# Moving the bonus products into the scan, tiling the low-rank products by columns, and taking three weight splits out of the expert stage

**Profiler page.** One profiled execution on the slowest core, in us unless ns is written; L12 is line 12 of the kernel. 1 busy time (PEld: TensorE's weight loads), 2 busy tenths in 40 slices (PEclk: granted clock), 3 DMA queues, 4 the chain that ended last, 5 costly groups with the idle time before them and its releaser, 6 DMA issues.

```text
span 666.5 us, 15287 instructions
## 1 busy us (share of the span) xinstructions
PE 594.4 (89%) x6749; PEld 391.6 (59%) x6749; DVE 358.3 (54%) x547; ACT 253.5 (38%) x348; POOL 95.8 (14%) x128
## 2 busy tenths in 40 slices
PE   4899979989998879999999469999998989999983
PEld 4775848868877768523332129998766763343321
DVE  4894997833476595613334075567753462342326
ACT  5464552443253334411211146456762352121113
POOL 6970054040033030000000000002212000000000
PEclk9999999999999989899999968999998999999988
DMA  9961533300000118999999960543400799999991
GB/s 309 277 225 45 177 122 131 104 4 5 4 4 4 66 52 317 411 407 409 409 409 409 400 220 3 189 149 137 144 15 1 260 399 409 409 407 408 409 390 68
DMA packets 48648, 145.24 MB, mean 218 GB/s; under 512 B 4808, under 2 KB 4976, under 8 KB 48576
## 3 DMA queue, kind: packets, MB, share of 16 engines
q1 hardware_dynamic: 47696, 142.28, 56.5%
q0 software_dynamic: 880, 1.91, 1.1%
HBM read 143.11 MB, written 1.05 MB: 216 GB/s over the span
## 4 chain that ended last, share of the span: by engine, by line
PE 70%; DVE 12%; DMA 5%; issue 4%; SPq 4%; ACT 4%; DVEq 0%; ACTq 0%
PE ps L2398 13%; PE ps L1861 7%; PE ps L1863 7%; PE ps L1862 7%; PE ps L2414 7%; DVE w_lo L1173 3%; DMA load<-in_moe_w_up_dram 2%; PE ps L2358 2%; PE ps L1904 2%; DMA w_ring<-in_w_kv_dram 2%; PE ps L2016 2%; PE ps L2431 2%; PE ps L2250 2%; PE ps L2023 2%; PE ps L2009 2%
## 5 line engine op out<-in xcount | busy, mean ns | idle before, releaser
L1173 DVE TENSOR_TENSOR w_lo<-w_ring,w_hi 128x2048 fp32r<-128x2048 f32 x32 | 75.7, 2369 | 32.8 <-ACT w_hi L711 21.9
L2398 PE MATMUL ps<-load,xe 128*32 128x512 f32 x768 | 88.2, 604 | 3.7 <-DMA load<-in_moe_w_up_dram 3.7
L711 ACT ACTIVATE w_hi<-w_ring 128x2048 fp32r<-128x2048 f32 x32 | 60.9, 1909 | 65.3 <-PE ps L1863 30.6
L1861 PE MATMUL ps<-w_hi,xa_hi 128*128 128x512 f32 x128 | 52.7, 412 | 13.1 <-issue 5.2
L2398 PEld LDWEIGHTS ps<-load,xe 128*32 128x32 f32 x768 | 23.5, 111 | 57.3 <-issue 49.3
L682 POOL TENSOR_TENSOR att<-att,causal 128x256 f32<-128x256 f32 x16 | 14.9, 950 | 255.0 <-ACT att L1109 255.0
L1862 PE MATMUL ps<-w_lo,xa_hi 128*128 128x512 f32 x128 | 51.5, 402 | 0.0
L1863 PE MATMUL ps<-w_hi,xa_lo 128*128 128x512 f32 x128 | 51.3, 401 | 0.0
L2414 PE MATMUL ps<-load,hs 128*32 128x512 f32 x384 | 45.3, 614 | 4.3 <-DMA load<-in_moe_w_down_dram 3.2
L1351 DVE SCALAR_TENSOR_TENSOR hact_s<-silu_s,slot_gates,ps 128x256 f32<-128x256 f32 x16 | 7.7, 480 | 69.3 <-ACT silu_s L822 34.9
L822 ACT ACTIVATE silu_s<-ps,slot_gates 128x256 f32<-128x256 f32 x16 | 7.6, 472 | 92.0 <-issue 73.3
(11 more groups left out here) (359 smaller groups left out, 1242.8 us busy)
## 6 DMA issues: line engine op xcount, KB each, us to landing
load<-in_moe_w_gate_dram SPq DMA_DIRECT2D x48, 512.0 KB, 14.8
load<-in_moe_w_up_dram SPq DMA_DIRECT2D x48, 512.0 KB, 15.0
load<-in_moe_w_down_dram SPq DMA_DIRECT2D x48, 512.0 KB, 15.1
w_ring<-in_rw_w_rkv_dram SPq DMA_DIRECT2D x24, 512.0 KB, 6.7
w_ring<-in_moe_w_gate_dram SPq DMA_DIRECT2D x16, 512.0 KB, 14.9
w_ring<-in_moe_w_up_dram SPq DMA_DIRECT2D x16, 512.0 KB, 15.0
w_ring<-in_moe_w_down_dram SPq DMA_DIRECT2D x16, 512.0 KB, 13.4
w_ring<-in_w_kv_dram SPq DMA_DIRECT2D x16, 512.0 KB, 5.1
```

The lines of the kernel that those rows point to most:

```text
L711: nc.scalar.activation(whi[n % HI][:, :, :], w_ring[n % RING][:, :, :], ACT.Copy).then_inc(hi_ready, 1)
L1173: nc.vector.tensor_tensor(wlo[n % LO][:, :, :], w_ring[n % RING][:, :, :], whi[n % HI][:, :, :].bitcast(f32), ALU.subtract).then_inc(lo_re ...
L1861: nc.tensor.matmul(dst, xh, wh, start=start, stop=False)
L2398: m = nc.tensor.matmul(PS[o, 4, :].rearrange("p (a f) -> p a f", a=2), xe[:, b, c0 + o.start:c0 + o.stop], w[c][:, i, :, :], start=b == 0, ...
```

**Starting point.**

| | us |
|---|---|
| three timed runs | 671.21, 671.25, 671.53; median 671.25 |
| the profiled execution | 668.22 |
| its span, first to last instruction | 666.5 |
| PE busy in the span | 594.4 (89%) |
| DVE busy | 358.3 (54%) |
| ACT busy | 253.5 (38%) |
| POOL busy | 95.8 (14%) |
| mean granted clock of PE, as a share of full speed | 0.97 |

**Computes.**

```python
for l in range(DEPTH):                       # DEPTH = 2
    hn = rmsnorm(h, norm_mix[l])
    if l == 0: h = h + rwkv7_time_mix(hn, ...)
    else:      h = h + stick_breaking_attention(hn @ sb_w_q, k_shared, v_shared) @ sb_w_out
    h = h + hier_moe(rmsnorm(h, norm_ffn[l]), ...)      # 16 experts, 2 per token
    if l == 0: k_shared, v_shared = rmsnorm(h, norm_kv) @ w_kv
return rmsnorm(h, norm_final)
```

```python
w = -softplus(-(w0 + tanh(xw @ w1) @ w2)) - 0.5        # rank 64
a = sigmoid(a0 + (xa @ a1) @ a2)                       # rank 64
g = sigmoid(xg @ g1) @ g2                              # rank 160
kk = normalize(k * k_k);  k = k * (1 + (a - 1) * k_a);  decay = exp(-exp(w))
y = wkv7_scan(r, decay, k, v, -kk, kk * a)
y = groupnorm(y) * lnx_w + lnx_b + sum(r * k * r_k) * v      # the last term is the bonus
return (y * g) @ w_out
```

**Change tried.** It has three parts, and some moves that follow from them.

1. **Low-rank products.** The eight w and the eight a products alternate, w in PE's columns 0 to 63 and PSUM partitions 0 to 63, a in 64 to 127. The last 32 columns of g are made in four column tiles of 32, each with two of the eight blocks; ACT copies the four partial sums (`g_parts`), and one product with `add_tiles` adds them, between the second factors of w.
2. **Bonus.** POOL multiplies r by k after the decays have been applied to both (they cancel), into `rk_sum`, in the first half of the scan behind its first masks (`key_sums`). DVE's sums are `key_bonus(0)`, behind the last level of the first half's inverses, and `key_bonus(1)`, behind that half's last state. `rk_row` has a place of its own (the arena grows by 4 KB a partition), and is loaded behind `ka_row`, ahead of pieces 4 to 11. The third exponential of each half gets a buffer `e2`, so that ACT doesn't wait for DVE in between. DVE's `split_lo(12)` moves into the scan too, behind the copy of `XT[1]`. In the r and v stretch DVE's splits of pieces 8 and 9 both come ahead of the k and a changes.
3. **Attention's first splits.** `next_dense` is gone. ACT splits pieces 16 and 17 ahead of the attention's norm and piece 18 behind it; DVE splits 16 ahead of the norm and 17 between its two gains.

The core of the diff:

```diff
-        rk_row = rplace("rk_row", [P, C], 96)
+        rk_row = rplace("rk_row", [P, C], 112.5)
+        e2 = rplace("e2", [P, NT, HALF], 92)
+        rk_sum = rplace("rk_sum", [P, NT, HALF], 26)
...
                 sp.dma_start(ka_row[:, :], ...).then_inc(rw["rows_loaded"], 16)
-                for n in range(4, 9):
-                    dense(n)
-                sp.wait_ge(rw["lora2"], 2)
                 sp.dma_start(rk_row[:, :], ...
-                             ).then_inc(rw["late_loaded"], 16)
-                for n in range(9, 12):
+                             ).then_inc(rw["rows_loaded"], 16)
+                for n in range(4, 12):
                     dense(n)
...
-                sp.wait_ge(rw["rk"], 2)
+                sp.wait_ge(rw["lora2"], 2)
                 sp.wait_ge(piece_used, 12)
...
-                for a in range(2):
+                def key_sums(a):
-                    pool.wait_ge(rw["r"], a + 1)
-                    pool.wait_ge(rw["kmod"], a + 1)
+                    pool.wait_ge(rw["decay_used"], 3 * a + 2)
...
                 to_mask(0)
+                key_sums(0)
+                key_sums(1)
                 bonus_rows(0, 0)
...
                 for p in range(NP):
-                    if p == NP - 1:
-                        next_dense(k, 0)
-                        next_dense(k, 1)
...
+                nc.scalar.activation(g_parts[:, :], PS[:, 7, 0:T], ACT.Copy).then_inc(rw["z"], 1)
                 nc.scalar.activation(zg[:, :], PS[:, 6, 0:T], ACT.Sigmoid).then_inc(rw["z"], 1)
-                nc.scalar.activation(zg2[:, :], PS[0:LG - P, 7, 0:T], ACT.Sigmoid).then_inc(rw["z"], 1)
+                act.wait_ge(rw["lora1"], 4)
+                nc.scalar.activation(zg2[:, :], PS[0:LG - P, 7, T:2 * T], ACT.Sigmoid).then_inc(rw["z"], 1)
...
+                for m in range(HI - 1):
+                    split_hi(nb + m)
                 norm(norms["attn"])
+                split_hi(nb + HI - 1)
...
+                    if a == 0:
+                        key_bonus(0)
                     dve.wait_ge(rw["xf_psum"], 4 * a + 2)
                     nc.vector.tensor_copy(XT[1][:, :, :]...)
+                    if a == 0:
+                        split_next(10)
...
+                split_lo(nb)
+                norm(norms["attn"], lambda: split_lo(nb + 1))
...
+                for b in range(NC):
+                    for i in range(2):
+                        o = slice(i * LW, (i + 1) * LW)
+                        mm = nc.tensor.matmul(PS[o, 4 + i, 0:T], lora1[:, b, o], mixed_[1 + i][:, b, :],
+                                              start=b == 0, stop=b == NC - 1)
+                for b in range(NC):
+                    mm = nc.tensor.matmul(PS[b % 4 * LT:(b % 4 + 1) * LT, 7, 0:T], lora1[:, b, 2 * LW + P:2 * LW + LG],
+                                          mixed_[3][:, b, :], start=b < 4, stop=b >= 4)
...
+                        if i + j == 0:
+                            pe.wait_ge(rw["masks"], 1)
+                            pe.wait_ge(rw["z"], 3)
+                            nc.tensor.matmul(PS[0:LG - P, 7, T:2 * T], add_tiles[:, :], g_parts[:, :],
+                                             start=True, stop=True).then_inc(rw["lora1"], 1)
```

105 lines of the change are left out of this document (44 added, 61 removed).

**Effect.** Change in run time: -3.2%.

| | before | after |
|---|---|---|
| median | 671.23 us (4 runs, 671.02 to 671.53) | 649.01 us (4 runs: 645.03, 645.42, 652.61, 654.07) |
| ratio | | 0.9681, 95% interval 0.9625 to 0.9737 |
| profiled execution | 668.22 us, span 666.5 | 645.42 us, span 643.7 |
| its mean granted clock | 0.970 | 0.985 |

The kernel is 3.2% faster. The forecast was 647.8 with a range from 645.0 to 652.0. The profiled executions differ by 22.8 us, where the sum said 23.45. But the four times of the changed kernel don't agree as those of the kernel before do: two lie at 645 with a clock of 0.985, two at 653 with 0.975.

The account below looks back on a forecast made before the run. PE, with 70% of the chain, was taken to bound the kernel, through its waits and its own work. 5.4 + 5.55 - 0.5 + 13.3 - 0.3 = 23.45 us off 671.25 gave 647.8, range 645.0 to 652.0.

Parts of the forecast that it names:

- Low-rank products, 5.4: In the rwkv stage, pairing w and a and tiling g's last columns was to shorten PE's chain by 5.4 us.
- The choice between 3.6 and 7.1 for the pairs: Low-rank products: the 16 of w and a were to take 3.6 us, two at once, against 7.1, nothing at once.
- The r and v stretch, 5.55: Rwkv stage: PE's waits for pieces 8 and 9 (4.2 us) and 1.35 us of low clock were to go.
- The scan, -0.5: Scan's first half: the moved bonus and split 12 were to cost 0.5 us beside POOL, bounds 0 and 4.5.
- The end of `moe0`, 13.3: End of `moe0`: without the two splits, the last rows were to be added at 386.7 instead of 400.0, 13.3 us gained.
- What takes the splits' place, -0.3: Ahead of the attention's norm: the moved splits on ACT and DVE were to cost 0.3 us, bounds 0 and 1.3.
- the idle time of 2.78 stays: End of `moe0`: PE's idle time of 2.78 us was to remain, argued against PE gaining more.
- a new wait ahead of the keys: Rival, attention's start: engines leave the expert branch late, so the keys start 2 to 3 us late, 650 to 651; chance 0.12.
- Pairs not at once: Rival, low-rank products: pairs of 64 columns don't run at once, costing 3.5 us, 651.3; chance 0.06.
- The scan pays: Rival, scan: DVE's new operations delay PE, at the bound of 4.5 us or 2, giving 649.3 to 651.8; chance 0.12.
- The clock falls in the scan: Rival, scan: new gaps lower PE's clock over 28.5 us, giving 676.3, slower than before; chance 0.03.
- PE gains more as its clock stays up: Rival, attention's transposes and nearby work: they take 1.5 to 3 us less, giving 645 to 646.5; chance 0.13.

**Why the prediction was right, and where it was lucky.**

**Low-rank products, 5.4.** Measured: block 8.25 (8.3 forecast), adding product 0.55 (0.45), r pieces start 5.49 us earlier, of which 0.22 were there before the block. So 5.3. For the two more changes of the tile form I had set 0.1; nothing beyond it shows. The choice between 3.6 and 7.1 for the pairs was right, and the exchange of loops shows why: 3.60 needs the turns.

**The r and v stretch, 5.55.** From the r pieces to the scan's transposes 11.62 - 5.49 = 6.1 us were won. Both waits are gone, and with them the stretch at clock 0.50. That the terms add up is shown by the parts alone. But the loss by the clock is a matter of the execution: in a second profile of the changed kernel it came back at 111, and the transposes stand at 114.16. That the first profile has none there was luck: nine of the eleven profiles with the new order have one.

**The scan, -0.5.** 0.3 in the first profile, 0.9 in the third, both at full clock in the scan. At the place that I priced, the contention costs nothing: I had the split at 3.24 us, it takes 2.72. What makes the rest is open. It is POOL that pays: its two operations beside the split take 4.54 us instead of 2.50. The Trainium skill ("SBUF — State Buffer", section "SBUF: two separate sides") says that whichever starts first has the shared ports for a whole instruction and the other blocks. The trace agrees: the first operation runs its 1.27 us from 149.56, the split issued at 150.26 takes 0.44 us longer than alone, and the second operation takes 3.32 us and ends 1.13 us behind the split. So it was held up for 2.05 us, most of the split's length.

**The end of `moe0`, 13.3.** Measured 13.3, in two profiles. Reading the end of `moe1` as the model was exact.

**What takes the splits' place, -0.3.** This step failed. I looked for it on ACT and DVE, and there it is as forecast: ACT's table is loaded at 376.9, DVE's split is done by 377.6. PE is late, by 2.66 us. The sentence "the idle time of 2.78 stays" was the mistake. The earlier trace rows showed the 2.78 with the DMA engines nearly idle; I moved the end of `moe0` 13 us forward, into loads, and asked of them only whether the weights would be in time. I had listed the last down weights and pieces 16 and 17, but not the loads of pieces 18 and 19 behind them. The trace of the kernel before has them (busy time, PEclk, DMA share, GB/s as above):

```profile
388.00:392.00 4.00, 4.00 (x18) 1.70 (x22) 3.40 (x6) 2.18 (x2) 0.00 (x0) 0.50 1.02 380
```

The DMA engines are full there until 392, and by my own shift PE's last product would end at 398.1 - 13.3 = 384.8. What the runs showed in place of "stays" is an idle time of 5.46 us, and 2.78 again with these loads held back. The rival of a new wait ahead of the keys, 2 to 3 us, had the right size, though it put the delay on the engines that split.

**Behind that.** From the attention's transposes to the end it was another 0.9 us less, all within `moe1`. The change has hardly won it: the three kernels with one part each have it as well, and the profile of the kernel before has a wait of 2.18 us for up weights in `moe1`, where the others have 1.5 at most. It is luck of the one execution that I counted from.

**The median.** Profile against profile, the sum was off by 0.6 us: 23.45 against 22.8, with the missed idle time (2.66, for which only the 0.3 of the splits were set aside) made up in part by 0.6 in the r and v stretch, 0.2 in the scan, 0.2 from an earlier start and 0.9 in `moe1`. The step from profile to median was weaker than it looks. I added 3.0 us because the kernel before had them. The changed kernel's profile fell among its fastest executions, 3.6 us below the first median, so that this difference came out near mine by luck. Over its 15 runs the median is 650.9 us, and one of three medians, 652.51, lies above my range. Had I known that its PE is bound at the places where the clock may fall, I would have set the range wider and higher.

**The rivals.** Pairs not at once: refuted. The scan pays: 4.5 and 2 us are refuted, under 1 us is what the two profiles at full clock show. The clock falls in the scan: the low stretches lie before and behind it, but for up to 4.1 us at its start and one of 6.8 us inside its second half, in the profile with the products in a row; and the kernel is 17.8 us or more below the kernel before in each median. PE gains more as its clock stays up: no, PE's transposes at 378.94 still run at the lower clock.

**What to carry to other kernels.**

When work ahead of a stage's end is taken away, list what else will be under way at the new time, and not only whether data are in time: what looks like a fetch of instructions at the change of stage shares the DMA engines with bulk loads. Loads that nobody needs yet are better held until the engines have passed it; one wait of SyncE brought more than all the fillers of idle time that were tried, and these added a wait of the same kind. And when a wait goes, part of the safety against the clock goes with it: low stretches that once fell into idle time now cost half their length, so the time varies more and must be judged by several runs, with the clock of each.
